# Expert weights in 2 MiB loads with 16 KB runs, guest results kept in DRAM, guest pieces at fixed turns

## The chip, the cores and the metric

One core of a Trainium2 chip runs the whole program. The metric is the device time of one execution in microseconds (us), lower is better. Times shown are medians of several executions.

## The reference, cut to what matters

The program computes two transformer blocks. The first ends in a mixture of 32 experts with four of them per token; the second begins with a projection of its context tokens by `w_in_2`, which does not depend on the first block.

```python
def expert_step(acc, params):
    w1, b1, w2, b2, gate_e = params
    u = xt @ w1 + b1                      # 256 tokens, 1024 -> 2048
    glu = jnp.minimum(u[:, ::2], SWIGLU_LIMIT)
    lin = jnp.clip(u[:, 1::2], -SWIGLU_LIMIT, SWIGLU_LIMIT)
    a = glu * jax.nn.sigmoid(SWIGLU_ALPHA * glu) * (lin + 1)
    out = a @ w2 + b2                     # 1024 -> 1024
    return acc + gate_e[:, None] * out.astype(jnp.float32), None
...
(na_qc, na_kc, ...) = jnp.split(uc @ w_in, IN_SPLITS, axis=-1)   # second block, context tokens
```

## The kernel before, in words

The program is a row of stages; a barrier of all engines stands between two of them. SP issues every weight load from its in-order queue, PE multiplies, ACT and DVE split, gate and copy, and all loads share the core's 16 DMA engines in the order of issue.

The stage around the change is `mixture` (L2118). It takes the experts two at a time, a **pair**, and reads all weights of both: 24 MiB a pair. In this execution there are 16 pairs. `ROUNDS = 15` of them are written out; the rest run in a loop with a trip count read from `n_pairs` (here one trip).

A pair is 14 **turns** (`TURNS`), and each engine has a generator that yields after each. PE's turns 0 to 7 are the up **steps** (`up`, L2219: 1024 rows of `w_mlp1` in 8 parts, both experts), turn 8 gathers the next pair's tokens (L2170), turn 9 turns the hidden values (L2179) and writes two bias rows, and turns 10 to 13 are the down steps (`down`, L2231). So a pair has 12 steps; each ends by raising `halves_done`. Ahead of the first up step PE writes two more bias rows (L2184) into the banks that the down steps have just filled, for which it waits until ACT has copied them out (`y_taken`, L2383). Ahead of steps 2 and 4 stand four matmul pairs that put the former pair's results back to their tokens (L2240).

Weights come in **pieces**. `moe_load` (L1883) loads a piece: 1 MiB, 128 partitions with one contiguous run of 8 KB each; a step needs two pieces, one of each expert. They go around eight places (`moe_spot`, `moe_place`): four in the `moe_ring` buffers and four in the four slots of `ring`. `load_step` waits until a step is done and then loads the two pieces that take its places, four steps ahead. The first pair's pieces 0 to 11 are loaded before the stage: four of them lie in the third `moe_ring` buffer and in `tok_c`.

The **guest** (`guest_projection`) is the second block's context projection, 41 chunks of `w_in_2`, run inside this stage. A chunk is loaded by SP (L1779), cast by ACT (L1802), its rest taken by DVE (L1829), and multiplied by PE two guest turns after its load (L1852, L1855). After the last chunk of each of nine column groups ACT copies the sums into `tok_c` and the feature tiles, which stay reserved on chip (`hold_tokens`) until the second block. `alternate` mixes 45 guest turns evenly into the 210 turns of the 15 rounds, on each engine alike.

After the loop SP waits for two steps before the last and refills `ring` for the next stage (L432), which begins with a projection (`project`, L770) and copies `tok_c` into `b_tok` (L561).

Of the kernel before, what the change touches and what calls it, by code (L numbers as in the profile page):

```python
# [56 lines left out]
MOE_PLACES, MOE_EXTRA, LEAD = 8, 4, 6  # L57
# [4 lines left out]
GUEST_SLOTS = 4  # L62
GROUPS = ((0, 1), (1, 2), (2, 4), (4, 6), (6, 8))
# [159 lines left out]
class Builder:  # L223
# [42 lines left out]
    def allocate(self):  # L266
        nc = self.nc
        self.banks = self.ctx.enter_context(nc.psum_tensor("banks", [P, 8, 512], F32))
# [4 lines left out]
        self.n_loaded = 0  # L273
        self.sums_ready = self.counter("sums_ready")
# [464 lines left out]
    def project(self, layout, width, tok, feat, clear=None, constants=None, head=None, norms=None, bufs=None, opened=0, kept=None):  # L739
# [3 lines left out]
        chunks, kept_at = len(layout), self.n_loaded + 16  # L743
# [8 lines left out]
        with ExitStack() as ctx, self.stage() as block:  # L752
# [80 lines left out]
            def _(dve):  # L833
# [3 lines left out]
                if norms:  # L837
                    asking, l, here = norms
                    flat = self.h[:, 0, :].rearrange("p (h d) -> p h d", d=HD)
                    turns = self.norms_vector(dve, tok, flat, self.cond[:, 0:4, 0:8], asking, l, here, kept_at)  # L840
# [267 lines left out]
    def attention(self, heads, units, side):  # L1108
# [7 lines left out]
        with ExitStack() as ctx, self.stage() as block:  # L1116
# [22 lines left out]
            def _(sp):  # L1139
                self.refill(sp, SLOTS)  # L1140
                for j in range(2):
                    self.moe_load(sp, j, j % 2, 0)
# [12 lines left out]
    def alternate(self, *threads):  # L1155
# [233 lines left out]
    def first_block(self):  # L1389
        nc = self.nc  # L1390
        self.held, self.held_tok = ExitStack(), ExitStack()
        with ExitStack() as moe, ExitStack() as first:
            bufs = self.split_buffers("pr", 2, first, "right")
            self.opening("b_ada", "norm1_g", bufs)
            self.moe_landed = [self.counter(f"moe_landed{i}").sem for i in range(MOE_PLACES + MOE_EXTRA)]
# [3 lines left out]
            self.norm_out_project(lambda sp: [self.moe_load(sp, j, j % 2, 0) for j in range(2, 6)])  # L1399
# [286 lines left out]
    def hold_tokens(self):  # L1686

        hold = lambda name, shape: self.sb(name, shape, ctx=self.held, side="right")
        gq, gk = (hold(f"b2_{n}0", [P, 2 * S]) for n in ("gq", "gk"))
        gg, lr = hold("b2_gg0", [P, 2, 2 * S]), hold("b2_lr0", [32, 2 * S])  # L1690
        return self.sb("b2_tok_c", [P, 2, TOKW], ctx=self.held_tok, side="right"), gq, gk, gg, lr

    def experts(self):
# [3 lines left out]
        with ExitStack() as ctx:  # L1697
# [14 lines left out]
            self.tokens = self.hold_tokens()  # L1712
            self.first_place = self.sb("moe_first_place", [P, 2, 2], ctx=ctx)
            self.rms_modulate("norm2_g", 3, 4, lambda sp: [self.moe_load(sp, j, j % 2, 0) for j in (6, 7)])
            self.mixture(self.route(comb, comb_t, b2, ctx), comb_t, b2, ctx)

    def guest_projection(self, halves_done):
# [5 lines left out]
        tok_c, gq, gk, gg, lr = self.tokens  # L1723
        feat = [gq[:, S:2 * S], gk[:, S:2 * S], gg[:, 0, S:2 * S], gg[:, 1, S:2 * S], lr[:, S:2 * S]]
        spare = self.moe_more[2][:, :, :].rearrange("p a (b c) -> p (a b) c", c=SPAN)
# [392 lines left out]
    def mixture(self, routing, comb_t, b2, ctx):  # L2118
# [39 lines left out]
        with self.stage() as block:  # L2158
# [176 lines left out]
            def _(act):  # L2335
# [57 lines left out]
                with act.Fori(ROUNDS, n) as i:  # L2393
                    for _ in pair(i):
                        pass
# [1300 lines left out]
```

## Time and profile before

| | us |
|---|---|
| median of 3 runs (lowest, highest) | 2391.82 (2386.54, 2393.46) |
| the profiled execution, its own time | 2393.04 |
| its span, first to last instruction | 2391.3 |
| PE busy in the span | 2260.6 (95%) |
| DVE, ACT busy | 961.1, 661.7 |
| expert weights loaded in pieces of 1 MiB | 194 + 188 + 2 |

Busy time is the union of an engine's instructions. A share of 95% says that PE seldom stood still, not that it could not be faster. The DMA rows give the mean busy share of 16 DMA engines and what they moved. A timeline row gives start, length, engine, line, operation, result and operands, count, and in brackets the idle time before it with what ended it.

### The profile page before, as it was taken

How to read it: one execution, taken by the hardware profiler on the slowest of the kernel's cores; microseconds unless marked ns; L12 is line 12 of the kernel's file. 1: busy time of each engine (PE TensorE's matmuls, PEld its weight loads, DVE VectorE, ACT ScalarE, POOL GpSimd, SP SyncE). 2: the span in 40 equal slices, each digit the busy share in tenths (PEclk: the TensorE clock that was granted, in tenths of full speed). 3: DMA queues.
4: the chain of work that ended last, by engine and by line, in shares of the span. 5: the costliest groups of instructions: out<-in, count | busy, mean ns of one | idle time of the engine just before them, and what ended most of it. 6: DMA issues, size and time to landing. Idle time of an engine off the chain costs nothing. (4 is left out here: it accounts for less than half of the span.)

```text
span 2391.3 us, 32696 instructions
## 1 busy us (share of the span) xinstructions
PE 2260.6 (95%) x13332; PEld 1425.4 (60%) x13332; DVE 961.1 (40%) x1734; ACT 661.7 (28%) x1062; POOL 117.1 (5%) x136
## 2 busy tenths in 40 slices
PE   7999999999999999999989988999999999989998
PEld 4866443334344444444447554678888878458997
DVE  3455322221122122221236665644344454656664
ACT  3343211110111111111034554342121253454333
POOL 0200000000000000000000041200000100111001
PEclk9999999999999999999999999999999999999999
DMA  9577799999999999999995444232332324445652
GB/s 347 159 290 271 293 414 417 420 419 420 415 413 412 420 418 419 419 419 418 420 359 190 141 142 151 78 89 79 106 106 78 107 79 146 156 145 142 177 180 84
DMA packets 238644, 619.29 MB, mean 259 GB/s; under 512 B 13696, under 2 KB 165248, under 8 KB 180000
## 3 DMA queue, kind: packets, MB, share of 16 engines
q1 hardware_dynamic: 238496, 617.21, 68.6%
q8 instruction: 106, 1.74, 0.3%
q14 instruction: 42, 0.34, 0.0%
HBM read 614.01 MB, written 1.05 MB: 257 GB/s over the span
## 5 line engine op out<-in xcount | busy, mean ns | idle before, releaser
L2219 PE MATMUL banks<-moe_ring,moe_x 128*64 128x512 f32 (+1 forms) x1296 | 233.7, 595 | 12.8 <-DMA moe_ring<-in_w_mlp 12.8
L2859 PE MATMUL banks<-ff_xhi,ff_whi 128*128 128x512 f32 (+1 forms) x704 | 238.7, 339 | 7.1 <-DVE ff_xlo L2755 6.4
L2859 PE MATMUL banks<-ff_xhi,ff_wlo 128*128 128x512 f32 (+1 forms) x704 | 237.6, 338 | 0.0
L2859 PE MATMUL banks<-ff_xlo,ff_whi 128*128 128x512 f32 (+1 forms) x704 | 237.5, 337 | 0.0
L2219 PE MATMUL banks<-ring,moe_x 128*64 128x512 f32 (+1 forms) x1248 | 219.8, 595 | 0.2 <-DMA ring<-in_w_mlp 0.2
L548 DVE TENSOR_TENSOR ff_wlo<-ring,ff_whi 128x2048 fp32r<-128x2048 f32 (+2 forms) x72 | 152.1, 2112 | 97.3 <-ACT ff_whi L539 94.9
L2463 DVE SCALAR_TENSOR_TENSOR res<-banks,mod,res 128x256 f32<-128x256 f32 x136 | 59.6, 480 | 276.8 <-PE banks L2240 266.6
L2219 PEld LDWEIGHTS banks<-moe_ring,moe_x 128*64 128x64 f32 (+1 forms) x1296 | 71.7, 126 | 156.9 <-issue 155.7
L539 ACT CAST ff_whi<-ring 128x2048 fp32r<-128x2048 f32 (+2 forms) x72 | 126.8, 1761 | 124.8 <-PE banks L2891 118.3
L2219 PEld LDWEIGHTS banks<-ring,moe_x 128*64 128x64 f32 (+1 forms) x1248 | 66.8, 126 | 142.3 <-issue 142.2
L2859 PEld LDWEIGHTS banks<-ff_xhi,ff_whi 128*128 128x128 f32 x704 | 134.3, 191 | 24.0 <-DVE ff_xlo L2755 6.2
L2859 PEld LDWEIGHTS banks<-ff_xlo,ff_whi 128*128 128x128 f32 x704 | 134.3, 191 | 13.9
L2859 PEld LDWEIGHTS banks<-ff_xhi,ff_wlo 128*128 128x128 f32 x704 | 134.3, 191 | 13.9
L1829 DVE TENSOR_TENSOR guest_wlo<-moe_ring,guest_whi 128x512 fp32r<-128x512 f32 (+1 forms) x41 | 28.0, 684 | 282.1 <-ACT guest_whi L1802 282.1
L2891 PE MATMUL banks<-ff_hid_hi,ff_whi 128*128 128x512 f32 (+1 forms) x352 | 119.2, 339 | 0.4 <-DVE ff_wlo L548 0.3
L2891 PE MATMUL banks<-ff_hid_lo,ff_whi 128*128 128x512 f32 (+1 forms) x352 | 118.3, 336 | 0.0
L2891 PE MATMUL banks<-ff_hid_hi,ff_wlo 128*128 128x512 f32 (+1 forms) x352 | 118.3, 336 | 0.0
L2231 PE MATMUL banks<-ring,moe_hid 128*64 128x512 f32 (+1 forms) x640 | 116.8, 597 | 0.0
L2231 PE MATMUL banks<-moe_ring,moe_hid 128*64 128x512 f32 (+1 forms) x640 | 113.2, 594 | 0.0
L1802 ACT CAST guest_whi<-moe_ring 128x512 fp32r<-128x512 f32 (+1 forms) x41 | 25.1, 613 | 311.5 <-DMA moe_ring<-in_w_in 311.5
L548 DVE TENSOR_TENSOR pr_wlo<-ring,pr_whi 128x2048 fp32r<-128x2048 f32 (+1 forms) x34 | 75.8, 2229 | 84.2 <-ACT pr_whi L539 84.2
L770 PE MATMUL banks<-pr_whi,pr_xhi 128*128 128x512 f32 (+3 forms) x272 | 101.3, 372 | 6.9 <-DVE pr_xlo L2755 5.2
(479 smaller groups left out, 3750.1 us busy)
## 6 DMA issues: line engine op xcount, KB each, us to landing
moe_ring<-in_w_mlp SPq DMA_DIRECT2D x194, 1024.0 KB, 12.6
ring<-in_w_mlp SPq DMA_DIRECT2D x188, 1024.0 KB, 11.3
ring<-in_w_ada SPq DMA_DIRECT2D x64, 1024.0 KB, 5.0
ring<-in_w_ffn_in SPq DMA_DIRECT2D x88, 512.0 KB, 5.1
ring<-in_w_in SPq DMA_DIRECT2D x60, 512.0 KB, 4.9
ring<-in_w_out SPq DMA_DIRECT2D x24, 512.0 KB, 4.6
ring<-in_w_ffn_out SPq DMA_DIRECT2D x32, 384.0 KB, 3.2
front<-in_w_ada SPq DMA_DIRECT2D x8, 1024.0 KB, 15.3
```

The source lines that it names most:

```text
L539: self.nc.scalar.copy(self.piece(bufs[0], x % depth, kn, width), src)\
L548: self.nc.vector.tensor_tensor(self.piece(bufs[1], x % depth, kn, width), src, self.piece(bufs[0], x % depth, kn, width).bitcast(F32), ALU ...
L770: mm = nc.tensor.matmul(target(g, out), a, b, start=(k == 0 and term == 0), stop=(k == KC - 1 and term == 2))
L1802: nc.scalar.copy(buffer(his[:, x % 2, :], x), buffer(raw[:, x % GUEST_SLOTS, :], x))\
L1829: nc.vector.tensor_tensor(buffer(los[:, x % 2, :], x), buffer(raw[:, x % GUEST_SLOTS, :], x), buffer(his[:, x % 2, :], x).bitcast(F32), AL ...
L2219: mm = nc.tensor.matmul(u_bank[o][c:c + n_cols, :], x[:, kk, c:c + n_cols], piece(i, 2 * kk + m)[:, 512 * o:512 * o + 512], start=False, s ...
L2231: mm = nc.tensor.matmul(y_bank[o][c:c + n_cols, :], hid[:, 2 * part + r, c:c + n_cols], piece(i, 2 * (ups + part) + m)[:, at:at + 512], st ...
L2463: return nc.vector.scalar_tensor_tensor(r, source, self.mod[:, 5, d, 0:1], r, ALU.mult, ALU.add)
L2859: mm = nc.tensor.matmul(bank[:, 0:width], w[:, k, :], xp[:, k, :], start=(k == 0 and term == 0), stop=(k == KC - 1 and term == 2))
L2891: mm = nc.tensor.matmul(self.bank[d][:, 0:width], w[:, k - k0, :], hp[:, k, :], start=(k == 0 and term == 0), stop=(k == fp - 1 and term = ...
```

## The change

It makes four edits that belong together.

- A piece becomes 2 MiB: two of the former pieces of one expert, 16 KB contiguous in each partition. It serves two steps. There are five places of 16 KB (three `moe_ring` buffers, two halves of `ring`), 12 pieces a pair. A place is given free after every second step; then SP loads two pieces, each five pieces ahead.
- The guest gets a buffer of its own (`guest_room`), which first also holds one piece of the first pair. Its results go to `guest_out` and from there by DMA to two DRAM tensors (`kept_tok`, `kept_feat`); the second block loads them at its start with six DMAs. `hold_tokens` and the copy out of `tok_c` go.
- `between` takes the place of `alternate` here: a guest turn behind turns 3, 7 and 13 of each pair (`GUEST_TURNS`), and behind turn 4 of the first two. Turn 13 is the last down step.
- `n_pairs` holds the pairs beyond the 15 rounds, and the loops run from 0. In the loop, four places are used.

```diff
-MOE_PLACES, MOE_EXTRA, LEAD = 8, 4, 6
+MOE_PLACES, MOE_FIRST, MOE_PIECES = 5, 6, 12
+GUEST_TURNS = (3, 7, 13)
...
+    def between(self, rounds, guest):
+        for turn in range(TURNS * ROUNDS):
+            next(rounds, None)
+            if turn % TURNS in GUEST_TURNS or turn in (4, 18):
+                next(guest, None)
...
     def guest_projection(self, halves_done):
...
         def sync(sp):
-            for turn in range(n + 4):
+            for turn in range(n + 6):
                 if turn == 0:
-                    sp.wait_ge(halves_done.sem, LEAD + 3)
+                    sp.wait_ge(halves_done.sem, 4)
...
+                x = turn - 5
+                if x in taken_at:
+                    kind, i, *_ = plan[x]
+                    sp.wait_ge(taken.sem, taken.at(taken_at[x]))
+                    src = out[:, nth[x] % 2, :, :]
+                    if kind == "tok":
+                        dst = self.dram["kept_tok"][:, :, SPAN * i:SPAN * i + SPAN]
+                    else:
+                        src, dst = src[0:plan[x][4], 0, 0:S], self.dram["kept_feat"][0:plan[x][4], i, :]
+                    sp.dma_start(dst, src).then_inc(kept.sem, 16)
                 yield
         def scalar(act):
...
                     act.wait_ge(sums.sem, sums.at(x + 1))
+                    if nth[x] >= 2:
+                        act.wait_ge(kept.sem, 16 * (nth[x] - 1))
...
     def moe_spot(self, i, j):
-        if isinstance(i, int) and i == 0 and j < MOE_PLACES:
-            return (j if j < MOE_PLACES // 2 else MOE_PLACES // 2 + j), 16
-        return (j + 4) % MOE_PLACES, i * 48 + 16 * ((j + 4) // MOE_PLACES)
+        if not isinstance(i, int):
+            place = (MOE_PLACES - 1, 0, 1, 2)[j % 4]
+            before = len([g for g in range(MOE_PIECES * ROUNDS) if self.moe_spot(g // MOE_PIECES, g % MOE_PIECES)[0] == place])
+            return place, (i - ROUNDS) * 48 + 16 * (before + j // 4 + 1)
+        g = MOE_PIECES * i + j
+        if g < MOE_FIRST:
+            return (0, 1, 2, MOE_PLACES, 3, 4)[g], 16
+        return (g - MOE_FIRST) % MOE_PLACES, 16 * ((g - MOE_FIRST) // MOE_PLACES + 2)
+    def moe_next(self, g):
+        return {0: 6, 1: 7, 2: 8, 3: None, 4: 9, 5: 10}.get(g, g + MOE_PLACES)
...
     def moe_load(self, sp, j, expert, i):
-        if j < 2 * KC:
-            w = self.dram["w_mlp1"][0].rearrange("e (c p r) n -> e c r p n", p=P, r=2)[own, j // 4, j // 2 % 2, :, :]
+        if j < KC:
+            w = self.dram["w_mlp1"][0].rearrange("e (c p r) n -> e c p (r n)", p=P, r=2)[own, j // 2, :, :]
...
                 def up(i, tiles, kk):
-                    step_landed(i, kk)
+                    if kk % 2 == 0:
+                        step_landed(i, kk // 2)
...
             @block.sync
-                def load_step(i, step, experts_of):
-                    sp.wait_ge(halves_done.sem, i * steps + (LEAD + step - 3))
-                    for j in (2 * step, 2 * step + 1):
-                        self.moe_load(sp, j, experts_of[j % 2], i)
...
                 def rounds():
                     own = {0: range(FIXED)}
...
+                    for nth in range(ROUNDS * TURNS):
+                        if nth % TURNS in STEP_TURNS:
+                            done = nth // TURNS * steps + STEP_TURNS.index(nth % TURNS) + 1
+                            if done % 2 == 0:
+                                sp.wait_ge(halves_done.sem, done)
+                                for g in (self.moe_next(done - 2), self.moe_next(done - 1)):
+                                    if g and g < MOE_PIECES * ROUNDS:
+                                        at, j = g // MOE_PIECES, g % MOE_PIECES
...
+                                        self.moe_load(sp, j, own[at][j % 2], at)
+                        yield
...
-                self.alternate((rounds(), TURNS * ROUNDS), (guest["sync"](sp), guest["turns"]))
+                self.between(rounds(), guest["sync"](sp))
                 n = trips(sp)
-                with sp.Fori(ROUNDS, n) as i:
-                    e = [expert_of(sp, i * 2 + m) for m in range(2)]
-                    for step in range(steps):
-                        load_step(i, step, e)
-                sp.wait_ge(halves_done.sem, n * steps + (LEAD - 2))
+                with sp.Fori(0, n) as i:
+                    e = [expert_of(sp, (i + ROUNDS) * 2 + m) for m in range(2)]
+                    for j in range(MOE_PIECES):
+                        sp.wait_ge(halves_done.sem, (i + ROUNDS) * steps + (j - 4 + 2 if j >= 4 else j - 2) // 2 * 2)
+                        self.moe_load(sp, j, e[j % 2], i + ROUNDS)
+                sp.wait_ge(self.guest_kept.sem, self.guest_kept.at(9 * 16))
+                sp.wait_ge(halves_done.sem, (n + ROUNDS) * steps)
                 self.issue_end = len(self.plan)
                 self.refill(sp, SLOTS)
```

SP's queue where the 15 rounds end and the loop begins. Before (`moe_n_pairs` is the trip count, `moe_item_expert` the expert numbers of the pair, `moe_halves_done` the count of steps done):

```order
L1883 ISA [waits moe_halves_done]
L1883 DMA moe_ring_2<-in_w_mlp2 128x2048
L1883 ISA
L1883 DMA moe_ring_2<-in_w_mlp2 128x2048
L2155 TENSOR_LOAD moe_n_pairs
L2155 ISA x2
L2552 UNCONDITIONAL_BRANCH
```

And with the change:

```order
L1909 ISA [waits moe_halves_done]
L1909 DMA ring<-in_w_mlp2 128x4096
L1797 DMA kept_tok<-guest_out 256x1x512 [waits guest_taken]
L2181 TENSOR_LOAD moe_n_pairs [waits moe_halves_done]
L2181 ISA x2
L2568 UNCONDITIONAL_BRANCH
```

Before, SP goes from its last load of the rounds straight to the trip count; now the load of the trip count stands behind a wait for steps done. By the diff the last of these waits is for `done` = 180, all steps of the 15th pair, and the loop's first four loads stand behind it.

PE's queue where one pair ends and the next begins, before (L2231 down, L2184 bias rows, L2219 up, L1852 a guest piece):

```order
L1852 MATMUL banks<-guest_whi_2082,guest_xlo_2085 128x512
L2231 MATMUL banks<-moe_ring,moe_hid 32x512 [waits moe_landed1,moe_landed0,moe_turned_taken]
L2231 MATMUL banks<-moe_ring,moe_hid 32x512 x15
L2231 MATMUL banks<-moe_ring_2,moe_hid 32x512 [waits moe_landed3,moe_landed2]
L2231 MATMUL banks<-moe_ring_2,moe_hid 32x512 x15
L2184 MATMUL banks<-vecs,moe_row_of 128x512 [waits moe_y_taken]
```

And with the change (L1870 a guest piece, L2210 bias rows, L2246 up):

```order
L1870 MATMUL banks<-guest_whi,guest_xhi 128x512 [waits guest_lo,guest_xlo]
L1870 MATMUL banks<-guest_wlo,guest_xhi 128x512
L1870 MATMUL banks<-guest_whi,guest_xlo 128x512
L2210 MATMUL banks<-vecs,moe_row_of 128x512 [waits moe_y_taken]
L2210 MATMUL banks<-vecs,moe_row_of 128x512
L2246 MATMUL banks<-moe_ring,moe_x 32x512 [waits moe_landed2,moe_landed1]
```

The guest piece that stood between two down steps now stands behind the last, ahead of the bias rows that wait for `y_taken`; and an up step's wait for landed pieces stands once for two steps.

## Rows read from the trace of the kernel before

**Rows 1.** The page, part 2: the span in 40 slices of 59.8 us

```profile
DMA  9577799999999999999995444232332324445652
GB/s 347 159 290 271 293 414 417 420 419 420 415 413 412 420 418 419 419 419 418 420 359 190 141 142 151 78 89 79 106 106 78 107 79 146 156 145 142 177 180 84
```

**Rows 2.** Who PE waited for, 250 to 1260 us: total, times, longest

```profile
PE banks L2184 <- ACT moe_y L2383: 17.7, 15, 1.2
PE banks L2219 <- DMA moe_ring<-in_w_mlp: 12.8, 14, 1.9
```

**Rows 3.** Stretches: busy us of PE, PEld, DVE, ACT, POOL, clock, DMA share, GB/s

```profile
250.00:310.00 60.00, 58.83 (x282) 25.34 (x282) 16.00 (x45) 12.88 (x26) 0.00 (x0) 1.00 0.79 308
...
1150.00:1212.00 62.00, 58.04 (x271) 23.89 (x269) 11.46 (x34) 5.31 (x13) 0.00 (x0) 1.00 1.01 420
```

**Rows 4.** PE's timeline at its pair ends

```profile
1107.33 0.51 PE L1852 MATMUL banks<-guest_whi,guest_xhi 128*128 128x512 f32 x1
...
1108.93 7.09 PE L2231 MATMUL banks<-moe_ring,moe_hid 128*64 128x512 f32 x32
1117.19 1.98 PE L2184 MATMUL banks<-vecs,moe_row_of 128*128 128x512 f32 x4 [1.18 <-ACT moe_y L2383]
...
1152.96 4.04 PE L2170 MATMUL banks<-moe_sel,moe_turned_h 128*128 128x128 f32 x32
...
1175.54 1.98 PE L2184 MATMUL banks<-vecs,moe_row_of 128*128 128x512 f32 x4 [1.17 <-ACT moe_y L2383]
...
1227.03 7.04 PE L2231 MATMUL banks<-moe_ring,moe_hid 128*64 128x512 f32 x32
```

**Rows 5.** DMA packets of a stretch with 2 KB runs (46 to 48 us)

```profile
DMA packets 411, 0.78 MB, mean 388 GB/s; under 512 B 32, under 2 KB 32, under 8 KB 411
```

**Rows 6.** DMA packets of a stretch with 8 KB runs (1170 to 1200 us)

```profile
DMA packets 1732, 12.62 MB, mean 421 GB/s; under 512 B 192, under 2 KB 192, under 8 KB 192
```

**Rows 7.** DMA issues by buffer: count, KB each, median us to landing

```profile
b_tok_c<-in_w_mlp SPq DMA_DIRECT2D x2, 1024.0 KB, 6.6
b_tok<-b_tok_c SPq DMA_DIRECT2D x1, 2048.0 KB, 8.9
...
out<-res SPq DMA_DIRECT2D x4, 256.0 KB, 2.3
```

**Rows 8.** PE's timeline in the first pair

```profile
259.57 1.99 PE L2247 MATMUL banks<-moe_comb_t,moe_b 32*128 32x256 f32 x8
```

**Rows 9.** Stretches of the first pair, columns as in rows 3

```profile
270.00:280.00 10.00, 10.00 (x49) 3.39 (x49) 3.86 (x15) 0.00 (x0) 0.00 (x0) 1.00 0.50 180
280.00:290.00 10.00, 10.00 (x61) 6.22 (x58) 6.83 (x17) 3.27 (x9) 0.00 (x0) 1.00 1.01 428
```

**Rows 10.** SP's queue in the first pair

```profile
219.13 0.81 SPq L1883 DMA_DIRECT2D b_tok_c<-in_w_mlp  x2
...
254.08 0.80 SPq L1883 DMA_DIRECT2D moe_ring<-in_w_mlp  x2
```

**Rows 11.** SP's queue, 1140 to 1260 us

```profile
1149.09 5.42 SPq L1883 DMA_DIRECT2D moe_ring<-in_w_mlp  x4
...
1227.23 7.34 SPq L432 DMA_DIRECT2D ring<-in_w_in  x10
```

**Rows 12.** SP reading trip count and expert numbers: ns, first and last start

```profile
L2155 SPq TENSOR_LOAD <-moe_n_pairs x1: 271/271/271, 1154.6 to 1154.6; - x1
```

**Rows 13.** The same for the expert numbers

```profile
L2156 SPq SEQ_ASSERT  x30: 18/18/37, 286.0 to 1156.4; - x30
```

**Rows 14.** An idle of PE and the clock after it (window columns as in rows 3)

```profile
121.53 4.45 PE L881 MATMUL banks<-tables,b_tok 128*64 128x128 f32 x24 [2.89 <-PEq L252]
```

**Rows 15.** The stretch of that idle

```profile
120.00:130.00 10.00, 7.30 (x52) 6.38 (x56) 5.61 (x11) 4.09 (x6) 0.37 (x3) 0.83 0.70 292
```

**Rows 16.** ACT and PE where the next stage begins: ACT

```profile
1240.71 1.90 ACT L539 CAST pr_whi<-ring 128x2048 fp32r<-128x2048 f32 x1 [4.23 <-PEq L252]
```

**Rows 17.** The same: PE

```profile
1245.42 0.47 PE L770 MATMUL banks<-pr_whi,pr_xhi 128*128 128x512 f32 x1 [1.86 <-DVE pr_xlo L2755]
```

More of the change, by code:

```diff
@@ L1140, in _ @@
                 self.refill(sp, SLOTS)
-                for j in range(2):
-                    self.moe_load(sp, j, j % 2, 0)
+                self.moe_load(sp, 0, 0, 0)
                 self.refill(sp, len(side["chunks"]) - SLOTS)
@@ L1760, in guest_projection @@
         outs = lambda x: [4, 5] if plan[x][0] == "tok" else [4 + plan[x][1] % 2]
-        needed, copies, last = [], 0, {4: 0, 5: 0}
+        needed, copies, last, taken_at = [], 0, {4: 0, 5: 0}, {}
         for x in range(n):
@@ L1781, in sync @@
                         at += width
+                x = turn - 5
[8 more added lines that the diff above has]
+                    sp.dma_start(dst, src).then_inc(kept.sem, 16)
                 yield
         def scalar(act):
-            for turn in range(n + 4):
+            for turn in range(n + 6):
                 if turn < 2:
@@ L1816, in vector @@
         def vector(dve):
-            for turn in range(n + 4):
+            for turn in range(n + 6):
                 if turn == 0:
@@ L1834, in tensor @@
         def tensor(pe):
-            for turn in range(n + 4):
+            for turn in range(n + 6):
                 x = turn - 2
@@ L2325, in _ @@
                 pe.wait_ge(turned_taken.sem, 4)
-                self.alternate((rounds(), TURNS * ROUNDS), (guest["tensor"](pe), guest["turns"]))
+                self.between(rounds(), guest["tensor"](pe))
                 n = trips(pe)
-                with pe.Fori(ROUNDS, n) as i:
-                    for _ in pair(i, even):
-                        pass
-                put_first(n)
-                put_second(n)
+                with pe.Fori(0, n) as i:
+                    for _ in pair(i + ROUNDS, even):
+                        pass
+                put_first(n + ROUNDS)
+                put_second(n + ROUNDS)
             @block.scalar
@@ L2380, in pair @@
                     yield
-                    act.wait_ge(halves_done.sem, i * steps + (LEAD + steps))
+                    act.wait_ge(halves_done.sem, i * steps + steps)
                     for c in range(2):
@@ L2390, in _ @@
                 act.wait_ge(self.items_ready.sem, self.items_ready.at(1))
-                self.alternate((rounds(), TURNS * ROUNDS), (guest["scalar"](act), guest["turns"]))
+                self.between(rounds(), guest["scalar"](act))
                 n = trips(act)
-                with act.Fori(ROUNDS, n) as i:
-                    for _ in pair(i):
+                with act.Fori(0, n) as i:
+                    for _ in pair(i + ROUNDS):
                         pass
@@ L2509, in _ @@
                 routing["vector"](dve, first_select)
-                self.alternate((rounds(), TURNS * ROUNDS), (guest["vector"](dve), guest["turns"]))
+                self.between(rounds(), guest["vector"](dve))
                 n = trips(dve)
-                with dve.Fori(ROUNDS, n) as i:
-                    for _ in pair(i, even, even):
+                with dve.Fori(0, n) as i:
+                    for _ in pair(i + ROUNDS, even, even):
                         pass
                 for d0 in range(0, KC, 2):
-                    add_put(n, d0)
+                    add_put(n + ROUNDS, d0)
@@ L2990, in norms_vector @@
             if t >= 2 * here:
-                dve.wait_ge(self.loaded, kept_at)
+                dve.wait_ge(self.kept_landed, 6 * 16)
             else:
@@ L3595, in kept @@
                     if context_out:
-                        self.load(sp, tok[:, 2:4, :], tok_c[:, :, :])
+                        sp.dma_start(tok[:, 2:4, :], self.dram["kept_tok"][:, :, :]).then_inc(self.kept_landed, 16)
+                        for f in range(5):
+                            dst = feat[f][:, S:2 * S]
+                            sp.dma_start(dst, self.dram["kept_feat"][0:dst.shape[0], f, :]).then_inc(self.kept_landed, 16)
                 def constants(sp):
```

116 lines of the change are left out of this document (48 added, 68 removed).

## The prediction, written before the changed kernel was run

> **What bounds the kernel now.** First the page's 40 slices [rows 1]: from slice 6 to slice 20 the loads run at 413 to 420 GB/s with the DMA engines busy throughout. That is the expert stage, 40% of the span, and all edits but one act there. Then the list of what PE waited for in that stage [rows 2]: 12.8 us on piece loads, about one wait a pair, and 17.7 us on ACT's copies of the down sums, 15 waits of 1.18 us. Third the stretches [rows 3]: in the first 60 us the loads reach 308 GB/s only, since the pieces loaded ahead fill the places; from then on about 420. So PE and the loads are nearly level, and the loads are the slower of the two: a pair's 25.17 MB take 59.9 us at 420 GB/s, and the last pair, from the end of the former's down steps (1175.54 - 1.17 = 1174.37) to its own (1227.03 + 7.04 = 1234.07), takes 59.7 [rows 4]. A pair with two or three guest chunks takes a little longer. The reader is to see two things: time taken off PE alone is handed to a wait for loads, and time in which the queue is empty is not won back.
>
> **The rate of the loads.** The trace has no load from DRAM in 16 KB runs. It has 2 KB runs at 388 GB/s [rows 5] and 8 KB runs at 421 [rows 6]; on one of 16 engines a run takes 16 x 2048 / 388 = 84.5 ns and 16 x 8192 / 421 = 311.3 ns. That is 0.0369 ns a byte and 8.9 ns a run. If the line holds, a 16 KB run takes 613.7 ns (427 GB/s), 8.9 ns less than two of 8 KB; a 2 MiB piece has 8 runs on each engine and takes 4.91 us instead of 4.98. Of the 192 pieces 6 are loaded ahead, 174 fall in the 15 rounds and 12 in the last pair: 174 x 0.071 = **12.4 us** less queue time in the rounds. The ends: no gain at all (two runs' worth for each 16 KB), and the bare slope without any cost a run, 604.7 ns, 24.9 us less. The one row with 16 KB runs is the copy of `tok_c`, 2 MiB in 8.9 us [rows 7]; it both reads and writes on-chip memory, so I take the line through the DRAM loads.
>
> **Guest results to DRAM.** Four stores of 512 KB, four of 128 KB, one of 32 KB: 2.65 MB, at 388 GB/s **6.8 us** of a queue that is otherwise full. Bounds: nothing, if stores pass beside loads; 23 us by the final stores, 256 KB landing in 2.3 us each [rows 7], which contains their latency. I take the rate, since a full queue hides latency. The load back takes the place of the 8.9 us copy and is no longer: nothing. ACT's new wait for a store two results back is covered by two guest turns, except once, where a store is issued one guest turn ahead; then it stands behind two pieces and at most a microsecond shows.
>
> **The start.** The first new loads now wait for two steps (259.57 [rows 8]) and not one. Before, the queue was also half empty from 270 to 280 us [rows 9], as SP stood at the guest's first wait; that hole mostly closes. The later release is 259.57 - 254.08 = 5.5 us [rows 10], the hole 5.0; with a few smaller gaps, since places come free two at a time, I charge **2 us** (bounds -3 and +6).
>
> **The guest piece behind the last down step.** 41 chunks start at the third guest turn, so 13 pairs have one there. PE's 1.6 us for a chunk (1107.33 to 1108.93 [rows 4]) covers ACT's 1.18 us: 13 x 1.18 = 15.3 us less of that wait. PE then arrives earlier at loads that are no earlier: I book **0**, and expect the same time as wait for pieces. Worth 15.3 us only if PE becomes the bound.
>
> **The end of the rounds.** Here something new is on the path. Before, SP read the trip count at 1154.6 us, 20 us before the 15th pair ended [rows 11, 12], and kept loading. Now it first waits for all 180 steps, though it has nothing to load after step 176. At step 176 (the gather at 1152.96) no more than the four pieces 176 to 179 can be on their way, and 176 has mostly come, as the loads never stopped: 13 to 15 us of work. PE needs 1174.37 - 1152.96 = 21.4 us to step 180, so the queue runs empty for 6 to 8 us. Then SP reads trip count and experts (1154.6 to 1156.4, and a load's 0.4: 2.2 us [rows 12, 13]) and the first bytes need their latency: two 1 MiB pieces on an empty queue landed after 6.6 us in the median [rows 7], 3.0 more than their transfer. The last pair then takes 2.2 + 3.0 + 12 x 4.91 + two last steps 7.05 = 71.2 us against 59.7: **+11.5 us**. PE stands about 12 us ahead of its first step there. After an idle of 2.89 us the trace shows half the clock for a while, a mean of 0.83 over 10 us, as 3.4 us at 1.2 GHz and the rest at 2.4 make it [rows 14, 15]. After four times that idle, with the loads as the bound, this costs between 0 and 3 us; I take **1**.
>
> **The next stage.** `ring` is refilled after the last step instead of two earlier (1227.23 [rows 11]), 7 us later. 512 KB from an empty queue lands some 5 us after 1234; the first cast is at 1240.71 [rows 16], and PE's first matmul waits for the split of the activations [rows 17]. Nothing, and at most 2 us if the cover is gone.
>
> **The sum.** -12.4 + 6.8 + 2 + 0 + 11.5 + 1 = +8.9 us on the profiled execution's 2393.04, so 2401.9. That execution is 1.2 us above the median of the three runs, 2391.82, so I forecast **2400 us**, 2394 to 2407 by the small terms.
>
> **The rivals.**
> - *Loads outrun PE (faster).* If the longer runs raise the rate so far that PE is the bound, both waits of PE go: -12.8 - 15.3, and the refill at the end of the rounds still shows with about 10 us: 2374. It decides at a rate: a pair of PE's time with three chunks is 58.35 (1117.19 to 1175.54, with one chunk) - 1.18 + 2 x 1.6 = 60.4 us, less 2.5 us of guest transfers and stores, so 12 pieces in 57.9 us, 435 GB/s. Against it: no stretch of 10 us shown exceeds 428 [rows 9], and the line gives 427. Chance 0.12. By the Trainium skill ("DMA: Bandwidth & Descriptors", section Bandwidth) a 1 MB load moves at 341 GB/s and a 16 MB load at 425, so that larger loads alone would make PE the bound and the sum 2374. The row of 1 MiB loads with 421 GB/s [rows 6] disagrees here, as the queue always holds several.
> - *The runs gain nothing (slower).* A 16 KB run may travel as two of 8 KB. Then the 13.3 us of the rate (186 x 0.071) are missing: 2414. For it: nothing in the trace shows such a run from DRAM. Against it: the regular gain from 2 to 8 KB. Chance 0.17.
> - *Stores beside the loads (no change).* If reads and writes do not share time, the 6.8 us go, 2394. The trace has no store in a full queue. Chance 0.12.
> - *ACT is held (slower still).* A chunk loaded behind turn 3 stands behind two pieces; ACT casts it ahead of copying the next gathered tokens. It lands a piece and its own 0.7 us after the last up weights, with the cast 6.2 us, while PE needs two steps, a chunk and a gather, 9.6 us. If the 3.4 us between are not there, each microsecond costs 13: 2414 to 2427. Chance 0.06.
>
> **How the numbers follow.** The forecast keeps 0.53. The range goes from 2386 (the bare slope, 2400 - 13.4) to 2416 (no gain, and 2 us of the small terms); it leaves out the PE-bound case, the held ACT and some edges. A measurement of this kernel can tell 0.3% from no change, 7.2 us: from 2384.6 to 2399.0. Faster: the first rival and an edge, 0.13. Same: the stores' rival and the lower half of the forecast, 0.37. Slower: the upper half, 0.27, and two rivals: 0.50.
>
> **What would show it.** The stretch of pairs 3 to 14 at 425 to 428 GB/s means the line holds; 420 or less, the second rival; 435, the first. PE's waits on ACT's copies should fall from 15 to 2 or 3, its waits on pieces rise to 30 to 40 us. At the end of the rounds one wait of 10 to 12 us ahead of the loop's first up step, the queue empty before it, and a halved clock for a few us. The forecast is wrong if that wait is absent, or if the pairs before it shorten by over a microsecond each.

## The result, and the profile after

The changed kernel takes **2429.23 us** (median of 4 runs, 2426.96 to 2431.79) against 2391.04 before in the same session; the ratio is 1.0162, 95% interval 1.0143 to 1.0181. It is slower, by 38 us. The forecast was 2400 with a range to 2416: the direction was right, the size was not: 38 us slower where 8 were forecast. The profiled execution took 2426.96 us, its span is 2425.2; all rows of this section are from it.

First the slices again (60.6 us each), where [rows 1] stood:

```profile
DMA  9577799999999999999777534232332324445652
GB/s 342 161 291 277 298 421 417 410 419 417 404 421 411 420 409 405 412 410 399 328 314 259 191 135 157 70 87 83 100 104 83 107 72 161 139 141 144 186 172 89
```

Before, the expert stage ran at 412 to 420 GB/s. Now its slices run between 399 and 421, and the one where the rounds end falls to 328. The rate of a slice is lower though each run is no slower, as the next rows show. The stretches (columns as in [rows 3]) show the DMA share falling below 1:

```profile
250.00:310.00 60.00, 60.00 (x291) 26.71 (x290) 16.36 (x46) 13.67 (x27) 0.00 (x0) 1.00 0.78 309
490.00:550.00 60.00, 56.39 (x444) 25.29 (x440) 13.54 (x37) 7.06 (x16) 0.00 (x0) 1.00 1.01 421
1090.00:1150.00 60.00, 56.25 (x258) 23.72 (x258) 11.46 (x34) 6.29 (x15) 0.00 (x0) 0.97 0.95 399
1150.00:1210.00 60.00, 43.50 (x202) 18.65 (x200) 9.70 (x30) 5.31 (x13) 0.00 (x0) 0.92 0.79 328
```

The runs themselves did what the line said. In a stretch in which the queue is full (1030 to 1060 us, DMA packets):

```profile
DMA packets 1005, 12.77 MB, mean 426 GB/s; under 512 B 112, under 2 KB 112, under 8 KB 242
```

426 GB/s is 16 x 16384 / 426 = 615 ns a run; the prediction had 613.7. So the loss is in time without any run. Who PE waited for, 250 to 1300 us (before: [rows 2]):

```profile
PE banks L2246 <- DMA moe_ring<-in_w_mlp: 36.5, 14, 11.8
PE banks L2246 <- DMA ring<-in_w_mlp: 16.3, 8, 2.7
PE banks L1870 <- ACT guest_out L1828: 2.8, 1, 2.8
PE banks L2210 <- ACT moe_y L2411: 2.3, 2, 1.2
```

The waits for ACT's copies fell from 15 to 2 as forecast. The up steps' waits for pieces are 52.8 us in 22 times; without the one of 11.8 they are 41 us, where the prediction had 30 to 40 in all. One pair's part of PE's timeline and, at the end of the rounds, the last pair's, as in [rows 4]:

```profile
1071.82 7.09 PE L2246 MATMUL banks<-moe_ring,moe_x 128*64 128x512 f32 x32
...
1100.77 8.78 PE L2246 MATMUL banks<-moe_ring,moe_x 128*64 128x512 f32 x32 [2.58 <-DMA moe_ring<-in_w_mlp]
...
1207.29 1.11 PE L2246 MATMUL banks<-ring,moe_x 128*64 128x512 f32 x1 [11.75 <-DMA moe_ring<-in_w_mlp]
...
1229.96 0.64 PE L2246 MATMUL banks<-ring,moe_x 128*64 128x512 f32 x1 [2.98 <-DMA moe_ring<-in_w_mlp]
...
1262.43 7.09 PE L2259 MATMUL banks<-moe_ring,moe_hid 128*64 128x512 f32 x32 [1.07 <-DMA moe_ring<-in_w_mlp]
```

An up step pair takes 7.09 us, its two 2 MiB pieces 9.8: the up steps eat the stock, and at the last of them (1100.77) PE waits 2.58 us. Waits of 2.6 to 3.5 us stand in this place in 11 of the 15 rounds. Behind six of the eleven the granted clock falls to its lower level, 1.2 GHz, for a while: behind this one the double step takes 8.78 instead of 7.09 us, with a granted clock of 0.83 in the mean of the ten us from 1100. Then SP's queue in the same pair and at the end of the rounds, and the stretches around the gather (1110.98):

```profile
1099.22 12.49 SPq L1909 DMA_DIRECT2D moe_ring<-in_w_mlp  x3
1125.58 0.85 SPq L1909 DMA_DIRECT2D ring<-in_w_mlp  x2
...
1171.22 0.33 SPq L1909 DMA_DIRECT2D ring<-in_w_mlp  x1
1171.60 0.55 SPq L1797 DMA_DIRECT2D kept_tok<-guest_out  x1
1194.70 0.35 SPq L1909 DMA_DIRECT2D ring<-in_w_mlp  x1
```

```profile
1100.00:1110.00 10.00, 9.23 (x34) 3.64 (x35) 0.81 (x4) 0.00 (x0) 0.00 (x0) 0.83 1.02 432
1110.00:1120.00 10.00, 10.00 (x61) 7.00 (x62) 5.38 (x16) 3.86 (x10) 0.00 (x0) 1.00 1.00 426
1120.00:1124.00 4.00, 4.00 (x22) 1.31 (x20) 0.00 (x0) 0.37 (x1) 0.00 (x0) 1.00 0.77 320
1124.00:1128.00 4.00, 4.00 (x22) 1.38 (x20) 0.00 (x0) 0.00 (x0) 0.00 (x0) 1.00 0.45 98
```

SP's last load of the up steps leaves by 1111.71; the next leaves at 1125.58, since between them PE gathers, turns and does two down steps before the first place is free. What was in the queue by 1111.71 lasts to some 1122, then it runs dry: DMA share 0.77, then 0.45. PE is fully busy in that stretch. The price comes later, as a wait in the next pair. At the end of the rounds the same stretch is 23.1 us long (1171.60 to 1194.70).

ACT's copies of the down sums mark the ends of the first, the 15th and the last pair:

```profile
307.84 1.08 ACT L2411 COPY moe_y<-banks 128x512 f32<-128x512 f32 x2 [10.09 <-PE banks L2259]
...
1192.43 1.07 ACT L2411 COPY moe_y<-banks 128x512 f32<-128x512 f32 x2 [10.09 <-PE banks L2259]
...
1269.56 1.07 ACT L2411 COPY moe_y<-banks 128x512 f32<-128x512 f32 x2 [11.37 <-PE banks L2259]
```

Before, these stood at 307.50, 1174.41 and 1234.11. So 14 pairs take 884.6 us instead of 866.9 (**+17.7**, forecast -3.6) and the last 77.1 instead of 59.7 (**+17.4**, forecast +12.5). What lies ahead of the first and behind the last changed by less than 2 us.

### The profile page after: what moved, and what is told of

It reads as the page before. It is cut to its first block and busy times, and to the rows that moved or that the text cites. A ratio compares the mean times of both kernels' runs of the same rounds, so it can differ in the third digit from the quotient of the medians.

```text
span 2425.2 us, 32061 instructions
## 1 busy us (share of the span) xinstructions
PE 2263.9 (93%) x13332; PEld 1440.3 (59%) x13332; DVE 961.6 (40%) x1734; ACT 660.6 (27%) x1062; POOL 117.0 (5%) x136
## 5 line engine op out<-in xcount | busy, mean ns | idle before, releaser
L2246 PE MATMUL banks<-moe_ring,moe_x 128*64 128x512 f32 (+1 forms) x1568 | 379.5, 606 | 20.5 <-DMA moe_ring<-in_w_mlp 12.2
L2246 PE MATMUL banks<-ring,moe_x 128*64 128x512 f32 (+1 forms) x976 | 269.7, 605 | 32.6 <-DMA moe_ring<-in_w_mlp 24.4
L2246 PEld LDWEIGHTS banks<-moe_ring,moe_x 128*64 128x64 f32 (+1 forms) x1568 | 117.5, 128 | 196.3 <-issue 195.5
L2259 PE MATMUL banks<-moe_ring,moe_hid 128*64 128x512 f32 (+1 forms) x784 | 184.8, 595 | 1.1 <-DMA moe_ring<-in_w_mlp 1.1
L1847 DVE TENSOR_TENSOR guest_wlo<-guest_room,guest_whi 128x512 fp32r<-128x512 f32 (+1 forms) x41 | 28.1, 686 | 372.1 <-ACT guest_whi L1818 372.1
L2246 PEld LDWEIGHTS banks<-ring,moe_x 128*64 128x64 f32 (+1 forms) x976 | 81.2, 128 | 150.6 <-issue 134.6
L1818 ACT CAST guest_whi<-guest_room 128x512 fp32r<-128x512 f32 (+1 forms) x41 | 25.3, 617 | 455.3 <-DMA guest_room<-in_w_in 455.2
L2259 PE MATMUL banks<-ring,moe_hid 128*64 128x512 f32 (+1 forms) x496 | 135.7, 595 | 0.0
```

The lines of the kernel that those rows point to most:

```text
L1818: nc.scalar.copy(buffer(his[:, x % 2, :], x), buffer(raw[:, x % GUEST_SLOTS, :], x))\
L1847: nc.vector.tensor_tensor(buffer(los[:, x % 2, :], x), buffer(raw[:, x % GUEST_SLOTS, :], x), buffer(his[:, x % 2, :], x).bitcast(F32), AL ...
L2246: mm = nc.tensor.matmul(u_bank[o][c:c + n_cols, :], x[:, kk, c:c + n_cols], piece(i, kk // 2 * 2 + m)[:, 2 * D * (kk % 2) + 512 * o:2 * D ...
L2259: mm = nc.tensor.matmul(y_bank[o][c:c + n_cols, :], hid[:, 2 * part + r, c:c + n_cols], piece(i, KC + part // 2 * 2 + m)[:, at:at + 512], ...
```

## The experiments

Theory A: SP's wait at the end of the rounds. Theory B: places come free, and pieces count as landed, two steps at a time, and five of them are too little room for that, so the queue empties once a pair. Against B stand S (the stores), G (the guest's fixed spots), R (the 16 KB runs themselves) and, inside it, K (the halved clock is what costs) against Q (it costs nothing). "Base" is the changed kernel without the wait of A, 2417.79 us.

### Without the wait at the end of the rounds

```diff
-                            if done % 2 == 0:
+                            if done % 2 == 0 and done < ROUNDS * steps - 2:
```

> Edit: in the 15 rounds SP no longer waits for steps 178 and 180, behind which it has nothing to load; the loop's own waits (178, 178, 180, 180) stay. Theory A (the wait for all 180 steps costs what the last pair lost): the last pair falls from 77.1 us to 60 to 64, the wait of 11.75 us ahead of its first up step and the empty queue of 13.4 us go, 2412 to 2417 us against 2429. Theory B (the coarse release, two steps at a time, empties the queue in every pair): B has no say on the last pair's start, but leaves the 15 rounds as they are, 61 to 66 us a pair, 18 us above the kernel before. Rival C (the last pair is slow for its four places and its wait order, not for the drain): less than 4 us gained, 2425 or more.

2417.79 us (2414.27 to 2425.52), ratio 1.0102 (1.0085 to 1.0119): 11.4 us less, A's size, and the two intervals do not overlap. The profiled execution is the longest of the four, 2425.5. In it SP goes on early and the wait of 11.75 is 2.82:

```profile
1176.02 0.33 SPq L1909 DMA_DIRECT2D ring<-in_w_mlp  x1
1176.39 0.55 SPq L1797 DMA_DIRECT2D kept_tok<-guest_out  x1
1190.50 0.35 SPq L1909 DMA_DIRECT2D ring<-in_w_mlp  x1
```

The last pair takes 1266.22 - 1197.22 = 69.0 us, 8.1 less than in the changed kernel but above the 60 to 64 of A: in the loop, with four places and release by two steps, PE still waits three times (2.82, 2.73, 2.13 us). The 15 rounds gain nothing: 14 pairs take 889.0 us in this long execution, against 884.6.

### Without the stores

In the guest's part of SP the nine stores go, ACT no longer waits for them, and the second block loads a weight tensor's bytes in place of `kept_tok` and `kept_feat`.

```diff
-                    sp.dma_start(dst, src).then_inc(kept.sem, 16)
...
-                        act.wait_ge(kept.sem, 16 * (nth[x] - 1))
```

> Edit: the nine stores of guest results and ACT's waits for them are left out; the second block loads as many bytes from a weight tensor instead, so its context tokens are other numbers. Theory B (coarse release): the queue is not full, so the stores fill holes in part; 2422 to 2428 us, PE's waits for pieces late in the up steps stay at 2.7 us. Theory S (the stores cost their bytes at the queue's rate, 6.8 us, or more, since they are slow or hold ACT): 6.8 us by the rate is 2422; if the stores were the cause of the 18 us in the rounds, 2411 or less. No change at all (2429) would mean that they run beside the loads.

2423.72 us (2422.03 to 2428.44), ratio 1.0138 (1.012 to 1.0156): 5.5 us less, though the two intervals overlap, so that the size is uncertain. It is near the 6.8 of the rate, and far from the 18 of S; the waits late in the up steps stay (2.67 us at 1100.29).

### The guest spread evenly

```diff
-                self.between(rounds(), guest["tensor"](pe))
+                self.alternate((rounds(), TURNS * ROUNDS), (guest["tensor"](pe), guest["turns"]))
```

(The same on ACT, DVE and SP.)

> Edit: the guest's 47 turns are again spread evenly over the 210 turns of the rounds, as before the change, on all engines; nothing else. Theory G (the fixed spots, three in each pair and one behind the last down step, cost the time): the 18 us of the rounds go back, 2414 us or less. Theory B (coarse release): within 6 us of 2429, the wait late in the up steps stays in most pairs, and PE's waits for ACT's copies of the down sums (15 of 1.2 us) return.

2428.63 us, ratio 1.0152 (1.0134 to 1.017): 0.6 us from the changed kernel. PE's waits for ACT's copies of the down sums return, 13.0 us in 11 times, and the waits for pieces fall to 45.7. G is out, and the prediction's 0 for the fixed spots held: time on PE is exchanged for time waiting for loads.

### Each piece as two loads with 8 KB runs

```diff
+        for half in range(2):
+            sp.dma_start(self.moe_place(place)[:, 2048 * half:2048 * half + 2048], w[:, 2048 * half:2048 * half + 2048])\
+                .then_inc(self.moe_landed[place], 16)
```

> Edit: every 2 MiB piece is loaded as two loads of 1 MiB with 8 KB runs into the same place, issued one behind the other at the same releases; PE waits for both. Only the run length is undone. Forecast's line (a 16 KB run saves 8.9 ns, and the queue is the bound): 186 pieces by 0.071 us, 13 us slower, 2442. Theory B (the queue runs empty once a pair and PE waits for the release, so the rate counts only while a burst is being moved): 2430 to 2440, with the waits late in the up steps longer by 0.2 to 0.5 us. Theory R (the 16 KB runs themselves, or a 2 MiB load's start, cost the time): faster, 2415 or less.

2433.24 us, ratio 1.0175 (1.0158 to 1.0192): 4.0 us more, and the intervals overlap. R is out, and so are the 13 us of the forecast's line. By the medians the longer runs are worth about a third of the 12.4 us here; that the rest goes into the empty stretches is what B says, and is not shown by this run alone.

### Ten places of 8 KB, free after one step

On the base; 1 MiB loads, each half place with its own semaphore, in the loop too.

```diff
+                            units = [u for u in after.get(step, (2 * step + 10, 2 * step + 11)) if u < 2 * steps * ROUNDS]
+                            if units:
+                                sp.wait_ge(halves_done.sem, step + 1)
...
-                    if kk % 2 == 0:
-                        step_landed(i, kk // 2)
+                    step_landed(i, kk)
```

> Edit, on top of the kernel without the wait at the end of the rounds (2417.8 us): the same 80 KB a partition is ten places of 8 KB, each given free after its one step and loaded again at once (1 MiB, 8 KB runs), five steps ahead; PE waits step by step; the loop too. Stored guest results and fixed guest spots stay. Theory B (the coarse release): the queue no longer runs empty behind the gather, the waits of 2.7 us split into ones below 2 us, no halved clock in the rounds: 2392 to 2400 us, which is the kernel before plus the 5.5 us that the stores cost. Rival R2 (the five places' total room, or the guest, is what is short): 2412 to 2422.

2395.34 us (10 runs, 2389.62 to 2396.5), ratio 1.0006 (0.9997 to 1.0016): 22.4 us less than the base with the same 80 KB of room, the same stores and shorter runs, as B said. Two of its stretches, of which [rows 3] are the counterpart, and PE's waits:

```profile
1030.00:1090.00 60.00, 57.84 (x270) 25.40 (x266) 13.24 (x37) 7.21 (x16) 0.00 (x0) 1.00 1.02 421
1090.00:1150.00 60.00, 56.91 (x264) 24.04 (x264) 11.45 (x34) 6.29 (x15) 0.00 (x0) 1.00 1.01 421
```

```profile
PE banks L2254 <- DMA moe_ring<-in_w_mlp: 9.7, 9, 1.3
PE banks L2214 <- DVE moe_lin L2493: 8.9, 7, 1.3
PE banks L2254 <- DMA ring<-in_w_mlp: 5.9, 7, 1.4
```

No wait for a piece is longer than 1.4 us, and in these stretches the queue is full at 421 GB/s. The last pair takes 61.1 us here and 69.0 in the base, so some 8 of the 22.4 us are the loop's. Taking the 5.5 us of the stores off gives 2389.8, the kernel before.

### Landing by halves, release unchanged

On the base: two loads a piece, issued at the same releases, with a semaphore for each half; PE waits at a step for that step's halves.

```diff
+    def unit(self, i, step, m):
+        place, count = self.moe_spot(i, step // 2 * 2 + m)
+        return self.moe_landed[2 * place + step % 2], count, self.moe_place(place)[:, 2048 * (step % 2):2048 * (step % 2) + 2048]
```

> Edit, on top of the kernel without the wait at the end of the rounds (2417.8 us): each 2 MiB piece is two loads of 1 MiB with a semaphore each, issued at the same coarse release, and PE waits at each step for that step's halves alone. Theory K: the waits of 2.7 us split in two shorter ones with a step between, the clock is not halved, 18 us less and 4 more for the 8 KB runs: 2400 to 2408. Theory B without K (only the release counts): 2414 to 2422.

2402.82 us, ratio 1.0044 (1.003 to 1.0059): 15.0 us less. The number is K's, but it does not separate K from the earlier landing itself; the next two runs bear on that. What B did not expect is the queue. Though places come free two steps at a time as before, it hardly empties any more:

```profile
1030.00:1090.00 60.00, 58.72 (x274) 26.40 (x276) 11.22 (x28) 7.14 (x16) 0.00 (x0) 1.00 1.02 420
```

The base has a DMA share of 0.97 and 407 GB/s there and 0.95 in the 60 us behind it; the run with two loads, with the same 8 KB runs and whole pieces waited for, has 0.99 and 407. Here no stretch of 60 us from 310 to 1210 is below 1.00, and PE's waits for pieces ahead of up steps fall from 43.3 to 24.0 us. So with five places it takes the late landing as well to empty the queue. A PE that is held up less gives its places back sooner; that this is the reason is argued and not shown.

### Matmuls in place of the wait

On the base: five, then two matmuls that nobody reads, ahead of the last double up step.

```diff
+                    if kk == 6:
+                        pe.wait_ge(put_added.sem, i * 4 + 3)
+                        for _ in range(5):
+                            nc.tensor.matmul(misc(0)[:, :], ident, b1, start=True, stop=True, skip_group_check=True)
```

> Edit, on top of the kernel without the wait at the end of the rounds (2417.8 us): ahead of the wait of the last double up step PE does five matmuls (2.5 us) into a bank that nobody reads. Release and loads are untouched. Theory K (the halved clock behind the 2.7 us wait makes the double step 8.78 and not 7.09 us, delays the release and so empties the queue): 10 pairs by 1.7 us, 2398 to 2406. Theory Q (the loads set the pace, and the late step costs nothing): 2414 to 2420; the same or slower.

2437.51 us, ratio 1.0185: slower by 20 us. The edit was mis-sized: five of these count as ten instructions.

```profile
1052.55 4.56 PE L2245 MATMUL banks<-vecs,tables 128*128 128x512 f32 x10
```

They fill more than the wait, and PE became the bound (its waits for pieces fell to 7.5 us). With two:

> As the run with five matmuls, but with two: the five took 4.56 us, more than the wait of 2.7 us they were to fill, so PE became the bound; two take 1.8 to 2.0 us and leave an idle of 0.7. Theory K (the halved clock behind the wait delays the release): no halved clock late in the up steps, 10 pairs by 1.7 us less, 2400 to 2408 against 2417.8. Theory Q (the late step costs nothing): 2414 to 2420.

2412.51 us (2408.86 to 2416.58), ratio 1.0083 (1.0062 to 1.0104): 5.3 us less than the base, and the two intervals overlap. In the trace the wait is filled and the double step has the full clock:

```profile
1093.25 1.98 PE L2245 MATMUL banks<-vecs,tables 128*128 128x512 f32 x4
...
1096.02 7.09 PE L2250 MATMUL banks<-moe_ring,moe_x 128*64 128x512 f32 x32 [0.79 <-DMA moe_ring<-in_w_mlp]
```

In the base's trace the clock is halved behind 8 of the 11 long waits of the rounds, here behind one. So the halved clock, 1.7 us each time, costs some 5 us and not the 17 of K; this is what is left after the PE time that the added matmuls take in the rounds without a long wait, so the clock's own price may be somewhat more. By this estimate most of the 15 us of the run with landing by halves is the earlier landing, not the clock.

### Without the guest: five places, six places, ten half places

All on the base, with the guest projection left out and other numbers of the same size loaded for the second block's context tokens. The sixth place is the guest's buffer.

```diff
-MOE_PLACES, MOE_FIRST, MOE_PIECES = 5, 6, 12
+MOE_PLACES, MOE_FIRST, MOE_PIECES = 6, 6, 12
...
+        own = (0, 1, 2, 5, 3, 4)
+        g = MOE_PIECES * i + j
+        return own[g % 6], 16 * (g // 6 + 1)
```

> Edit, on top of the kernel without the wait at the end of the rounds: the guest projection is left out (loads, casts, matmuls, stores); the second block loads other numbers of the same size for its context tokens. Five places of 16 KB, coarse release. It is the base of the next run. PE then needs some 56.8 us a pair, 12 pieces 58.9 us by 613.7 ns a run. Theory B (too little room for a release of two steps): the queue still runs empty behind the gather, pairs of 60 to 62 us, 2370 to 2385.

> Edit, on top of the run without guest: the guest's buffer is a sixth place of 16 KB, loads go six pieces ahead; the release stays coarse, the runs 16 KB. Theory B: the queue never empties from the second pair on, stretches at 425 to 428 GB/s, pairs of 58.9 us, 15 to 25 us less than with five places, and 10 to 14 us less than ten places of 8 KB without guest: 2350 to 2356. Rival R (the 16 KB runs do not give 427 GB/s even in a full queue): as ten places of 8 KB, 2362 to 2368. Rival C (coarse release is the loss whatever the room): no less than 8 us below the five places.

> Edit: the kernel with ten places of 8 KB and release by single steps, without the guest as in the two runs beside it. The queue is full at 419 to 421 GB/s, pairs of 59.8 us; from 2395.3 go 10.7 MB of guest loads (25.6 us) and 5.5 us of stores: 2362 to 2368.

Five places: 2391.15 us (6 above the range expected). Six: **2347.22**, 43.9 us less, where 15 to 25 were expected. Ten of 8 KB: 2360.53 (1.5 below its range). With five places, the first and the 15th pair's end and the last:

```profile
304.81 1.07 ACT L2411 COPY moe_y<-banks 128x512 f32<-128x512 f32 x2 [10.09 <-PE banks L2259]
...
1163.67 1.07 ACT L2411 COPY moe_y<-banks 128x512 f32<-128x512 f32 x2 [10.09 <-PE banks L2259]
1231.65 1.07 ACT L2411 COPY moe_y<-banks 128x512 f32<-128x512 f32 x2 [10.64 <-PE banks L2259]
```

With six:

```profile
304.42 1.07 ACT L2408 COPY moe_y<-banks 128x512 f32<-128x512 f32 x2 [10.09 <-PE banks L2256]
...
1131.06 1.07 ACT L2408 COPY moe_y<-banks 128x512 f32<-128x512 f32 x2 [10.09 <-PE banks L2256]
1188.09 1.07 ACT L2408 COPY moe_y<-banks 128x512 f32<-128x512 f32 x2 [10.09 <-PE banks L2256]
```

A pair of the rounds takes (1163.67 - 304.81) / 14 = 61.3 us with five places and 59.0 with six, where 12 pieces at 613.7 ns a run are 58.9. The last pair, whose loop goes from four places to six, takes 68.0 and 57.0. So 32 of the 43.9 us are the rounds' and 11 the last pair's. Release and landing are by two steps in both: for them it is room that is short. How much of it goes through the clock is not separated: it is halved behind 13 of the 14 long waits of the rounds with five places, and behind 5 of 9 with six. Packets of 790 to 820 us, with six places of 16 KB:

```profile
DMA packets 885, 12.81 MB, mean 427 GB/s; under 512 B 103, under 2 KB 103, under 8 KB 103
```

and with ten places of 8 KB:

```profile
DMA packets 1740, 12.67 MB, mean 422 GB/s; under 512 B 193, under 2 KB 193, under 8 KB 193
```

The two differ by 2360.53 - 2347.22 = 13.3 us, in a full queue. Run length is not all of it, since room and release differ too: of the profiled executions' difference 8.6 us lie in 14 pairs (826.6 against 835.2), 2.6 in the last and 4.1 ahead of the first pair's end.

### Six places with the guest

On the base: the sixth place is found by three load slots for the guest, its low halves in `stat`, its results in `moe_b2` and one small buffer.

```diff
-GUEST_SLOTS = 4
+GUEST_SLOTS = 3
...
+        los = self.over("guest_wlo", [P, 2, SPAN], self.stat, 0, F32R)
+        out_tok = self.over("guest_out", [P, 2, SPAN], self.b2)
```

> Edit, on top of the kernel without the wait at the end of the rounds: the whole program with the guest, and a sixth place of 16 KB. Room for it: the guest keeps three load slots in place of four, its low halves lie in a buffer that is free in the rounds (stat), its results in the bias table of the first pair (moe_b2, dead after it), one buffer for the wide results and one slot for each narrow one, a semaphore for each store. Release by two steps and 16 KB runs stay. Theory B (room for a release of two steps is all that was short): the run with six places and no guest, 2347.2, plus the guest's loads (10.7 MB at 418 GB/s, 25.6 us) and its stores, 5.5: 2376 to 2382, faster than the kernel before by 9 to 15 us. Rival (the guest's stores or its smaller buffers hold ACT and PE, or the queue still empties once the guest is in it): 2388 to 2400.

2391.1 us (12 runs, 2387.25 to 2395.23), ratio 0.9999 (0.999 to 1.0008): 38 us below the changed kernel, 27 below the base, and level with the one before, 9 above the range that I expected. One stretch, PE's waits, and the ends of the first, the 15th and the last pair:

```profile
1030.00:1090.00 60.00, 57.66 (x268) 25.52 (x266) 13.26 (x37) 7.10 (x16) 0.00 (x0) 1.00 1.01 427
```

```profile
PE banks L2206 <- DVE moe_lin L2487: 11.0, 10, 1.3
PE banks L1877 <- ACT guest_out L1830: 4.8, 1, 4.8
PE banks L2247 <- DMA moe_ring<-in_w_mlp: 4.2, 3, 2.7
PE banks L2197 <- ACT moe_x L2368: 4.0, 7, 1.2
```

```profile
312.14 1.07 ACT L2412 COPY moe_y<-banks 128x512 f32<-128x512 f32 x2 [10.09 <-PE banks L2260]
...
1174.05 1.07 ACT L2412 COPY moe_y<-banks 128x512 f32<-128x512 f32 x2 [10.09 <-PE banks L2260]
1235.69 1.07 ACT L2412 COPY moe_y<-banks 128x512 f32<-128x512 f32 x2 [10.09 <-PE banks L2260]
```

PE hardly waits for loads (4.2 us), and more for DVE and ACT. But the queue is full as well: from 437 to 1057 us its DMA share is 1.01 at 422 GB/s (before: 1.02 at 418). So PE and the loads are level again, and the run does not tell which of them sets the pair, (1174.05 - 312.14) / 14 = 61.6 us. Against the kernel before, the 14 pairs take 861.9 us and not 866.9, which is 5.0 less where the forecast had 3.6 less; but the first pair ends 4.6 us later (2.8 of it ahead of its first up step) and the last takes 61.6 and not 59.7. In this one pair of executions the rounds gain and their two ends give it back. Why the ends are longer was not tested.

## Why the prediction missed

**The rate of the loads** was right in its line and wrong in its place. A 16 KB run takes 615 ns against 613.7 forecast. Without the guest and in a full queue six places of 16 KB are 13.3 us below ten of 8 KB; that this is 186 x 0.071 = 13.2 is partly luck, as the two differ in more than the run length. In the changed kernel the queue is not always full, and the longer runs are worth about 4, which is not clear of noise.

**The step that failed** stands under the start: "with a few smaller gaps, since places come free two at a time, I charge 2 us (bounds -3 and +6)". The trace of before, in which the loads never stopped from the second pair on [rows 3], was of places given back at each step, and said nothing on coarser ones: with release at each step PE's stretch without one behind the gather is a step shorter. In its place 14 pairs took +17.7 us, where all the terms of the rounds made -3.6, and two-step release and landing cost 22.4 us net of the shorter runs. The landing has no term in the sum at all, though PE's queue showed its wait standing once for two steps; giving PE the halves one by one, with the release as it was, took 15.0 us off and kept the queue nearly full. I had the stock (five pieces ahead) and PE's longest stretch without a release (the gather at 4.04 us, two down steps at 7.09, turns and a guest chunk) from rows shown, and did not set the one against the other.

**The end of the rounds** was right: the first wait is 11.75 us ("about 12 us"), and taking the wait away gave 11.4 against 11.5. The last pair itself lost only 8.1 of its 17.4 us by that, in one profiled execution each; the rest was missed, and goes with the loop's four places and two-step release, behind which PE waits three times more (2.98, 1.07 and 1.07 us). **The clock's** price, 1 us there, has no run of its own. **The stores** cost 5.5 us by the medians (6.8 forecast), with overlapping intervals. **The fixed spots** cost nothing, as forecast. **The start and the next stage** moved by less than 2 us.

**The rivals.** "Loads outrun PE" did not come about even with six places and the guest: the loads run at 422 GB/s there, below the 435 that it asked for, and a pair takes 61.6 us and not 60.4. The page it named, the Trainium skill's "DMA: Bandwidth & Descriptors" (section Bandwidth), has a 1 MB load at 341 GB/s and one of 16 MB at 425. With loads queued behind each other this case has 422 for 1 MiB and 427 for 2 MiB, so here a load's size matters little where another stands behind it. None of the rivals was an emptying queue. A rule of the Trainium skill points there: by "Perfetto Trace Analysis" (section Optimization Strategy) the same gap repeating on the engine that should be saturated can mean that there is not enough on-chip memory for the next tile (buffer count, tile sizes). The trace agrees: such a gap stands in 11 of the 15 rounds, and with one place more and the guest PE's waits for pieces are down to 4.2 us. Without the guest one place more takes 43.9 us off, though gaps of 2.1 to 2.7 us stay in 9 rounds.

Adding up: 2429.2, less 11.4 (the wait at the end), less 22.4 (two-step places), less 5.5 (stores) is 2389.9, the kernel before within 0.1%. That the parts add up is assumed, and the stores' part is not clear of noise. Left open is how the 22.4 us divide between landing (15.0 with the halves apart) and release, as the loop and the order of the places changed too in the last step.

## What to carry to other kernels

When a transfer unit is doubled in the same room, work out the longest stretch in which the consumer frees nothing, and compare it with what the queue then holds: longer runs paid only where the queue did not empty. Count in what late landing adds to that stretch. A unit that serves two steps should land, and be given back, by step where the room is short; otherwise it needs one place more. And where PE and the loads are level, lifting the limit of one gives little: the sixth place took 5 us off the rounds, and a longer start and end took them back.

## What was not expected of the hardware

The line through 2 KB and 8 KB runs [rows 5, 6] holds at 16 KB: 615 ns a run in the changed kernel, 427 GB/s with six places. PE's clock fell to half behind waits of 2.6 us (8.78 us for the double step), while the longest wait for a piece before was 1.9 us [rows 2] and the stretches of [rows 3] stay at 1.00. Yet not every wait of that length did it: in the changed kernel six of the eleven waits of 2.57 to 3.45 us in the rounds were followed by a lower granted clock, and five were not. These two waits of 2.71 us show one of each:

```profile
909.50 8.78 PE L2246 MATMUL banks<-moe_ring,moe_x 128*64 128x512 f32 x32 [2.71 <-DMA moe_ring<-in_w_mlp]
...
1163.96 7.09 PE L2246 MATMUL banks<-ring,moe_x 128*64 128x512 f32 x32 [2.71 <-DMA ring<-in_w_mlp]
```
